# Modulation weights multiplied as four column strips of TensorE, with four block buffers and one turn per block

### Which function is being tuned?

```python
for i in range(DEPTH):                                   # DEPTH = 2, D_MODEL = 1024
    mod_p = jnp.split((jax.nn.silu(c_ctx) @ w_mod[i] + b_mod[i])[None, None, :], 6, axis=-1)
    mod_s = jnp.split((jax.nn.silu(c) @ w_mod[i] + b_mod[i])[:, None, :], 6, axis=-1)
    hp = adaln(xp, norm_mix_g[i], mod_p[0], mod_p[1])
    hs = adaln(xs, norm_mix_g[i], mod_s[0], mod_s[1])
    ...
```

### What was edited?

The array is used as four strips of 32 columns. The two activated vectors are padded with zeros to 32 columns. For each slice of the contraction, four matmuls take 128 of the block's 512 columns each, and strip j writes partitions 32j to 32j+31 of the bank. There are four weight buffers and four banks in place of two. VectorE copies 128 partitions x 128 elements for each block. The turn at the end is one matmul for each block against picked columns of the identity, 24 in place of 96 transposes.

```diff
@@ -233,60 +233,70 @@
     nc, d = k.nc, k.dram
     N = DEPTH * 6 * KT // 4
     TILES = DEPTH * 6 * KT
+    NB, STRIP = 4, 32
+    assert N % NB == 0 and STRIP * 4 == P
     with ExitStack() as ctx:
         sb, sem = k.stage(ctx, "mod")
-        cond, silu = sb("cond", [P, KT, 2]), sb("silu", [P, KT, 2])
+        cond, silu = sb("cond", [P, KT, 2]), sb("silu", [P, KT, STRIP])
         bias = sb("bias", [P, TILES, 2])
-        w = sb("w", [P, 2, KT, 4 * P])
-        rows = sb("rows", [2, TILES * P])
+        w = sb("w", [P, NB, KT, 4 * P])
+        rows = sb("rows", [P, N, P])
         out = k.mod[:].rearrange("p l s k g -> p (l s k) g")
-        small, activated = sem("small_loaded"), sem("silu_ready")
-        w_loaded = [sem(f"w{b}_loaded") for b in range(2)]
-        made, taken, turned = [sem(f"row{b}_ready") for b in range(2)], sem("rows_taken"), sem("turned")
+        small, cleared, activated = sem("small_loaded"), sem("silu_cleared"), sem("silu_ready")
+        w_loaded = [sem(f"w{b}_loaded") for b in range(NB)]
+        made, taken = [sem(f"row{b}_ready") for b in range(NB)], [sem(f"row{b}_taken") for b in range(NB)]
+        turned = sem("turned")
         block = ctx.enter_context(nc.Block())
 
         @block.sync
         def _(sp):
             sp.dma_start(cond[:], d["cond"]).then_inc(small, 16)
             sp.dma_start(bias[:], d["b_mod"]).then_inc(small, 16)
-            for b in range(2):
+            for b in range(NB):
                 sp.sem_inc(made[b], 1)
-            with sp.Fori(0, N // 2) as i:
-                for b in range(2):
+            with sp.Fori(0, N // NB) as i:
+                for b in range(NB):
                     sp.wait_ge(made[b], i + 1)
-                    sp.dma_start(w[:, b], d["w_mod"][bass.ds(2 * i + b, 1)].rearrange("o p k n -> p (o k) n")
+                    sp.dma_start(w[:, b], d["w_mod"][bass.ds(NB * i + b, 1)].rearrange("o p k n -> p (o k) n")
                                  ).then_inc(w_loaded[b], 16)
 
         @block.scalar
         def _(act):
             act.wait_ge(small, 32)
-            nc.scalar.activation(silu[:], cond[:], ACT.Silu).then_inc(activated, 1)
+            act.wait_ge(cleared, 1)
+            nc.scalar.activation(silu[:, :, 0:2], cond[:], ACT.Silu).then_inc(activated, 1)
 
         @block.tensor
         def _(pe):
             pe.wait_ge(activated, 1)
-            with pe.Fori(0, N // 2) as i:
-                for b in range(2):
+            with pe.Fori(0, N // NB) as i:
+                for b in range(NB):
                     pe.wait_ge(w_loaded[b], 16 * (i + 1))
-                    pe.wait_ge(taken, 2 * i + b + 1)
+                    pe.wait_ge(taken[b], i + 1)
                     for kt in range(KT):
-                        last = nc.tensor.matmul(k.ps[0:2, b, 0:4 * P], silu[:, kt, :], w[:, b, kt],
-                                                start=(kt == 0), stop=(kt == KT - 1))
+                        for j in range(4):
+                            last = nc.tensor.matmul(k.ps[j * STRIP:(j + 1) * STRIP, b, 0:P], silu[:, kt],
+                                                    w[:, b, kt, j * P:(j + 1) * P],
+                                                    start=(kt == 0), stop=(kt == KT - 1))
                     last.then_inc(made[b], 1)
-            pe.wait_ge(taken, N + 2)
-            for t in range(TILES):
-                last = nc.tensor.transpose(k.ps[:, 2, 2 * t:2 * t + 2], rows[:, t * P:(t + 1) * P],
-                                           k.c("ident")[0:2, 0:2])
+            for b in range(NB):
+                pe.wait_ge(taken[b], N // NB + 1)
+            pick = k.c("ident").rearrange("p (j m) -> p j m", m=STRIP)[:, :, 0:2]
+            for n in range(N):
+                last = nc.tensor.matmul(k.ps[:, 2, 8 * n:8 * (n + 1)].rearrange("p (j g) -> p j g", g=2), rows[:, n],
+                                        pick, start=True, stop=True)
             last.then_inc(turned, 1)
 
         @block.vector
         def _(dve):
-            dve.sem_inc(taken, 2)
-            with dve.Fori(0, N // 2) as i:
-                for b in range(2):
+            nc.vector.memset(silu[:], 0.0).then_inc(cleared, 1)
+            for b in range(NB):
+                dve.sem_inc(taken[b], 1)
+            with dve.Fori(0, N // NB) as i:
+                for b in range(NB):
                     dve.wait_ge(made[b], i + 2)
-                    nc.vector.tensor_copy(rows[:, bass.ds((2 * i + b) * 4 * P, 4 * P)], k.ps[0:2, b, 0:4 * P]
-                                          ).then_inc(taken, 1)
+                    nc.vector.tensor_copy(rows[:, bass.ds(NB * i + b, 1)].rearrange("p o n -> p (o n)"),
+                                          k.ps[:, b, 0:P]).then_inc(taken[b], 1)
             dve.wait_ge(small, 32)
             dve.wait_ge(turned, 1)
             nc.vector.tensor_tensor(out, k.ps[:, 2, 0:2 * TILES].rearrange("p (q g) -> p q g", g=2), bias[:], ALU.add)
```

### What did one profiled run look like?

How to read it: one execution, slowest core, us unless ns; L and a number is a source line. 1 busy time by engine, 2 the same in 40 slices (tenths; PEclk the granted TensorE clock), 3 DMA queues, 4 the chain that set the end, 5 groups by cost and what they waited for, 6 DMA issues and landing times. The chain is left out here.

```text
span 6326.3 us, 78762 instructions
## 1 busy us (share of the span) xinstructions
PE 5026.4 (79%) x27154; PEld 4344.5 (69%) x27154; DVE 4386.6 (69%) x7959; ACT 1691.0 (27%) x2272; POOL 864.8 (14%) x548
## 2 busy tenths in 40 slices
PE   7677767764498999999577777877854589999998
PEld 1366666664357988998576666767854359899997
DVE  0255555459857999999455556565369749999998
ACT  0022222211153333333211112212111243333333
POOL 0000000001003333333000000000011003333332
PEclk9788888887559999999798888888977559999999
DMA  7211100101039999998000000000110149999996
GB/s 269 96 34 34 38 18 30 54 24 35 1 146 375 399 388 394 405 404 355 29 24 24 21 16 18 24 24 21 54 35 25 47 182 382 392 405 406 402 404 261
DMA packets 287008, 1058.65 MB, mean 167 GB/s; under 512 B 24176, under 2 KB 130928, under 8 KB 214256
## 3 DMA queue, kind: packets, MB, share of 16 engines
q0 software_dynamic: 73728, 536.90, 20.9%
q1 hardware_dynamic: 176240, 385.02, 16.9%
q10 hardware_dynamic: 36864, 134.23, 5.4%
HBM read 998.92 MB, written 57.15 MB: 167 GB/s over the span
## 5 line engine op out<-in xcount | busy, mean ns | idle before, releaser
L1880 POOL DMA_INDIRECT dense_ring<-in_peer_uv,rows x512 | 769.9, 1504 | 1976.8 <-DVE dense_total L2010 1227.9
L1894 PE MATMUL psum<-peer_in_hi,dense_u_hi 128*128 128x384 f32 x2048 | 692.0, 338 | 65.8 <-DVE dense_u_lo L1992 65.8
L1894 PE MATMUL psum<-peer_in_hi,dense_u_lo 128*128 128x384 f32 x2048 | 691.3, 338 | 0.0
L1894 PE MATMUL psum<-peer_in_lo,dense_u_hi 128*128 128x384 f32 x2048 | 689.9, 337 | 0.0
L2010 DVE SCALAR_TENSOR_TENSOR dense_total<-dense_ring,dense_scaled,dense_total 128x1024 f32<-128x1024 f32 x508 | 629.3, 1281 | 0.1
L1997 DVE SCALAR_TENSOR_TENSOR dense_ring<-dense_ring,tokens 128x1024 f32<-128x1024 f32 x512 | 624.6, 1220 | 0.0
L1905 PE MATMUL psum<-dense_v_hi,dense_a_hi 128*128 128x512 f32 x1536 | 598.2, 389 | 9.4 <-DVE dense_a_lo L2026 9.3
L1905 PE MATMUL psum<-dense_v_hi,dense_a_lo 128*128 128x512 f32 x1536 | 602.6, 392 | 0.0
L1905 PE MATMUL psum<-dense_v_lo,dense_a_hi 128*128 128x512 f32 x1536 | 602.0, 392 | 0.0
L1610 POOL TENSOR_TENSOR top_w_lo<-top_w,top_w_hi 128x1024 fp32r<-128x1024 f32 x32 | 94.6, 2975 | 3415.6 <-ACTq L1577 3415.6
L1894 PEld LDWEIGHTS psum<-peer_in_hi,dense_u_hi 128*128 128x128 f32 x2048 | 387.9, 189 | 78.4 <-DVE dense_u_lo L1992 68.7
(11 more groups left out here) (348 smaller groups left out, 10268.5 us busy)
## 6 DMA issues: line engine op xcount, KB each, us to landing
dense_u<-in_peer_u SPq DMA_DIRECT2D x256, 512.0 KB, 8.9
dense_v<-in_peer_uv ACTq DMA_DIRECT2D x256, 512.0 KB, 8.9
mod_w<-in_w_mod SPq DMA_DIRECT2D x24, 2048.0 KB, 7.8
gate_matrix<-gate_stage SPq DMA_DIRECT2D x12, 4096.0 KB, 11.1
dense_g<-gate_matrix SPq DMA_DIRECT2D x128, 384.0 KB, 12.4
gdn_w<-in_gdn_w_in SPq DMA_DIRECT2D x48, 512.0 KB, 3.3
ssd_w<-in_ssd_w_in SPq DMA_DIRECT2D x40, 512.0 KB, 3.3
top_w<-in_peer_w_q SPq DMA_DIRECT2D x32, 512.0 KB, 4.1
```

The costliest lines, as they stand in the source:

```text
L1880: nc.gpsimd.indirect_dma_start(out=ring[:, s % RING], out_offset=None, in_=uv_dram, in_offset=bass.IndirectOffsetOnAxis(ap=rows[:, s // NG ...
L1894: last = nc.tensor.matmul(out, w[:, b, cut], parts[x][:, kt], start=(kt == 0 and m == 0), stop=(kt == KT - 1 and m == 2))
```

### How long did it take before?

| what | value |
|---|---|
| median of three runs | 6328.99 us (6315.76 to 6331.24) |
| span of the profiled execution | 6326.3 us |
| TensorE, matmul busy | 5026.4 us (79%) |
| VectorE busy | 4386.6 us (69%) |
| transfers, mean over the span | 167 GB/s |
| modulation: first weight transfer issued | 23.18 us |
| modulation: bias add starts | 222.45 us |

### What was predicted before the run?

TensorE's passes bound the old modulation stage; transfers and issue, both 5.2 us a block, would bound the new one. Ending near 162 instead of 222.8 us saves 60 us, less some 4 us allowed: 6273 us expected, between 6258 and 6312.

### What happened to the run time?

Run time went down by 0.98%.

The changed kernel took 6272.34 us (median of 4 runs, 6257.0 to 6280.82) against 6328.61 us for the kernel before; the ratio is 0.9902, with a 95% interval of 0.9878 to 0.9926. The profiled execution has a span of 6275.4 us against 6326.3 us.

A forecast was written before the change was run, and what follows sets the result against it.

The forecast's parts named there:

- TensorE's passes bound the old stage: Modulation stage: TensorE sets its pace, 32 passes of 512 columns in 13.9 us per pair of blocks, 0.43 us each.
- all of it comes off the end: Modulation stage: the next stage's first work waits for the barrier behind it, so whatever is saved shortens the kernel.
- The transfer limit: Modulation weights: 50.3 MB at 404 GB/s takes 125 us, or 5.2 us a block.
- The issue limit: Modulation passes, if strips overlap: 0.082 us each from the old turn, 64 x 0.082 = 5.2 us a block.
- The turn of rows into columns: End of the modulation stage: a turn of 48 passes takes about 4 us.
- The sum for the stage's end: Modulation stage: first block at 31, 126 us of blocks, eviction 0.7 us, turn about 4 us; ends near 162.
- 60 us of gain for the stage: Modulation stage: ends near 162 us instead of 222.8, 60 us less.
- the 4 us allowed for imperfect overlap: Modulation stage: some 4 us of the 60 us gain set aside for imperfect overlap or transfer.
- Without any overlap of strips: Modulation blocks: 64 x 0.107 = 6.9 us remains; only buffer waits and half the turn go, 20 us; kernel about 6308 us.
- The strongest way to a slower time: Modulation passes in turn, weight loads bare: 12.1 us a block, stage 290 us, kernel about 6436; slower by over 0.3%: 0.07.

The follow-up runs named there:

- the six profiles: One profiled execution each: kernel before, the change, strips in turn, four strips with two buffers, four buffers alone, kernel before with eight empty VectorE instructions.

### Why was the prediction right, and which of its terms were not?

**The main cause.** The kernel became faster because the four strips run at the same time. A block of modulation weights took TensorE 6.9 us before and 1.95 us after at the full clock (3.6 us at the half), and with that the stage passed from TensorE to the transfers, which now run at 431 GB/s in place of 275. The stage's bias add starts at 156.0 us in place of 222.5. With the same passes ordered strip by strip, TensorE was busy without a gap for 131 us, the bias add came at 171.3 us, and the kernel's time was 0.9936 of the time before (0.9913 to 0.9958), against 0.9902 (0.9878 to 0.9926) for the change. With four buffers and the old passes the bias add came at 206.5 us, and with the strips and two buffers at 183.1 us. So the buffers alone are worth 16 us of the stage, the strips alone 39, both together 66: more than their sum of 55. With the buffers alone TensorE was busy for 166 us without a gap; with the strips alone it waited for a transfer before every block.

**What bounds the stage, and that its gain reaches the end.** That TensorE's passes bound the old stage held, and the gain reached the next stage in full: it began 66.4 us earlier, as the bias add did. That all of it comes off the end did not hold: 51 us of it were left there in the profiled execution. (The prediction put the old stage's end at 222.8 us; that is the end of the bias add, which starts at 222.45.)

**The transfer limit.** The prediction took 404 GB/s from other stages, 5.2 us a block. The stage reached 431 GB/s, and the 24 blocks took 116 us (31.0 to 147.0) in place of the 126 that the prediction summed: 10 us in its favour.

**The issue limit.** The prediction took 0.082 us a pass, 5.2 us a block, as the least that TensorE needs to issue passes, from the old turn of rows into columns by 96 transposes. This was the wrong step, though it did no harm, since the transfers bind the stage at 4.9 us a block. A pass cost 1.95 / 64 = 0.031 us on average in the changed kernel. The 0.082 us was neither a floor of issue nor a price at the full clock: in the old turn successive starts were 62 ns apart at first and 107 ns after the clock fell, and the granted clock over the turn was 0.73. So that turn gave no bound for passes in different strips. The Trainium skill, "TensorE: Matmul & The Clock Gate", Part 3 (Packing small matmuls), says that packed tiles span about one matmul plus 4 ns for each further tile. The trace agrees in kind, with 6 to 7 ns in place of 4: at the full clock a group of four starts within 20 ns, and the next four 110 ns after it.

**The turn of rows into columns.** Its 48 passes were put at 4 us, at the old turn's price, and took 8.28. Their starts are 112 ns apart for the first twenty and 213 ns for the rest, at the half clock, where the old turn had 62 and 107. Each now loads 128 x 128 of weights where the old one loaded 2 x 128; that this doubles the price was not tested. It is 4 us the other way. The sum for the stage's end was 162 us; 162 - 10 + 4 is the 156 that was measured.

**What the prediction did not have.** Some 12 us were given back in a loop that the change does not touch, over the eight heads of the second mixer. VectorE's program is eight instructions longer ahead of it, and each of seven further rounds of that loop then begins with 3.2 us of no work in place of 0.64, right behind the loop's branch, while packets of instructions arrive. Eight empty instructions added to the kernel before produced the same 3.2 us and the same 36 packets in place of 3; there the loop took 15 us longer. The Trainium skill, "Runtime: NRT & Kernel Launch", Instruction fetch mechanics, says that a taken branch whose target lies outside the window of loaded instructions has to wait for a fetch; the trace agrees, with two packets of 8 KB starting around the branch at each of the seven gaps and none of these packets where the gap is 0.64 us.

The forecast of 6273 us against 6272.34 measured is therefore closer than its reasoning: 60 us of gain for the stage were really 66, and the 4 us allowed for imperfect overlap stand where 10 us (medians) to 15 us (profiles) were lost behind the stage, some 12 of them in that loop. An expert loop that no kernel changed varies by up to 17 us between the six profiles, and the four runs of the changed kernel lie 24 us apart, so agreement to a microsecond is chance.

**The two ways to a worse time.** Without any overlap of strips a block would have kept its 6.9 us; it took 1.95 to 3.6. The strongest way to a slower time, strips in turn with every weight load laid bare, 0.189 us a pass, did not occur either: even when the program was ordered strip by strip, passes of one strip were 109 ns apart, so no load came on top of them.

### What carries over to other kernels?

Where a matmul has few output rows and its time is that of the streamed columns, cut the columns over strips of the array and alternate the strips in the innermost loop: here four passes ran in the time of one. Before counting the gain, work out the next limit from the transfers and give them enough buffers; one of the two alone gave 16 or 39 us of 66. When a change adds instructions ahead of a long loop on an engine, compare the idle time at the turns of the later loops as well: a shift of eight instructions cost 12 to 15 us here, and a shift of two nothing.

### What did the runs show of the hardware that was not expected?

- With the strips in turn, two strips seem to overlap at the seams: starts follow at 6, 30 and 79 ns where passes of one strip are 109 ns apart, and 16 passes take 1.34 us in place of 1.74. Passes of the next strip would then start before the last passes of the strip before, although they stand behind them in the program. A record does not name its strip, so this is inferred from the distances and not shown.
- A turn of the loop over heads costs VectorE 0.64 us, or 3.2 to 4.3 us, with the number of instructions ahead of the loop: 0.64 in the kernel before and with two more, 4.3 with four more, 3.2 with eight more. The number of 8 KB packets in the loop is 3 or 36, with nothing between in six profiles.
- TensorE's granted clock over the blocks fell from 1.00 to 0.79 where TensorE waited for a transfer before each block, and was 1.00 with the strips in turn, where it was busy without a gap. The fall cost nothing while transfers bound the stage. In the turn of rows into columns behind the blocks the clock fell to the lower level in all six kernels: it is 0.73 there before the change, 0.64 after it, and 0.62 with the strips in turn. So the waits before the blocks are not what slows that turn; at the lower level its passes start 213 ns apart in place of 112.
